# One place for the semaphore waits of the matmuls of an attention iteration

### What does this kernel compute?

```python
def _stick_breaking(q, k, v, q_pos, k_pos):
    z = einsum('bhqd,bhkd->bhqk', q, k) * (SB_HEAD_DIM ** -0.5)
    mask = k_pos[None, :] < q_pos[:, None]
    log_1m = where(mask, log_sigmoid(-z), 0.0)
    later = cumsum(log_1m, axis=-1, reverse=True) - log_1m
    a = where(mask, exp(log_sigmoid(z) + later), 0.0)
    return einsum('bhqk,bhkd->bhqd', a, v)
```

### What was edited?

Each operation gets a group. The key, triangle, ones and value products of one iteration share one. When the queue of an engine is emitted, the first operation of a group takes over the waits of all its members, the highest value per semaphore; the others find their values known and wait for nothing.

```diff
-    def op(self, eng, fn, reads=(), writes=(), dma_res=None):
+    def op(self, eng, fn, reads=(), writes=(), dma_res=None, grp=None):
         idx = len(self.ops)
         o = Op(idx, eng, fn, dma_res)
+        o.grp = grp
...
             known = {}
-            for o in by_eng.get(ename, []):
+            q = by_eng.get(ename, [])
+            for qi, o in enumerate(q):
                 need = {}
-                for d in o.deps:
-                    t = ops[d].ticket
-                    if t is None:
-                        continue
-                    sem, val = t
-                    k = id(sem)
-                    if k not in need or need[k][1] < val:
-                        need[k] = (sem, val)
+                srcs = [o]
+                if o.grp is not None and (qi == 0 or q[qi - 1].grp != o.grp):
+                    qj = qi + 1
+                    while qj < len(q) and q[qj].grp == o.grp:
+                        srcs.append(q[qj])
+                        qj += 1
+                for so_ in srcs:
+                    for d in so_.deps:
+                        t = ops[d].ticket
+                        if t is None:
+                            continue
+                        sem, val = t
+                        k = id(sem)
+                        if k not in need or need[k][1] < val:
+                            need[k] = (sem, val)
...
                 mm(zb.ap[0:nk, 0:T], KT3[hp0:hp0 + 64, p, n0:n0 + nk], qs3[hp0:hp0 + 64, p, 0:T], True, True,
-                   [KT.r, qs.r], [zb.r])
+                   [KT.r, qs.r], [zb.r], grp=cur_grp[0])
...
-                mm(cb.ap[0:nk, 0:T], tri.ap[0:nk, 0:nk], sps.ap[0:nk, 0:T], True, bi == 0, [tri.r, sps.r], [cb.r])
+                mm(cb.ap[0:nk, 0:T], tri.ap[0:nk, 0:nk], sps.ap[0:nk, 0:T], True, bi == 0, [tri.r, sps.r], [cb.r],
+                   grp=cur_grp[0])
                 if bi > 0:
                     sr = srun[(bi - 1) % 2]
-                    mm(cb.ap[0:nk, 0:T], ones.ap[0:128, 0:nk], sr.ap[0:128, 0:T], False, True, [ones.r, sr.r], [cb.r])
+                    mm(cb.ap[0:nk, 0:T], ones.ap[0:128, 0:nk], sr.ap[0:128, 0:T], False, True, [ones.r, sr.r], [cb.r],
+                       grp=cur_grp[0])
...
                 mm(ob.ap[0:64, 0:T], Vt3[0:nk, blk, h * 64:(h + 1) * 64], as_.ap[0:nk, 0:T],
-                   bi == 0, bi == nblk - 1, [Vt.r, as_.r], [ob.r])
+                   bi == 0, bi == nblk - 1, [Vt.r, as_.r], [ob.r], grp=cur_grp[0])
...
+            cur_grp = [None]
             for it in range(len(units) + len(stages) - 1):
+                cur_grp[0] = ("a2", sidx, it)
                 for sidx_, stf in enumerate(stages):
```

More of the change, by code:

```diff
@@ L41 @@
 class Op:
-    __slots__ = ("idx", "eng", "fn", "deps", "dma_res", "needs_inc", "ticket")
+    __slots__ = ("idx", "eng", "fn", "deps", "dma_res", "needs_inc", "ticket", "grp")
     def __init__(self, idx, eng, fn, dma_res):
@@ L51, in __init__ @@
         self.ticket = None
+        self.grp = None
 class Sched:
@@ L371, in dma, with mm @@
             S.op(q, fn, reads=reads, writes=writes, dma_res=res)
-        def mm(out_ap, lhsT, rhs, start, stop, reads, writes):
+        def mm(out_ap, lhsT, rhs, start, stop, reads, writes, grp=None):
             S.op("pe", lambda e: e.matmul(out_ap, lhsT=lhsT, rhs=rhs, start=start, stop=stop),
-                 reads=reads, writes=writes)
+                 reads=reads, writes=writes, grp=grp)
         def tr(out_ap, in_ap, ident_ap, reads, writes):
```

### Where does the old version spend its time?

How to read it: one execution, slowest core, us unless ns; L and a number is a source line. 1 busy time by engine, 2 the same in 40 slices (tenths; PEclk the granted TensorE clock), 3 DMA queues, 4 the chain that set the end, 5 groups by cost and what they waited for, 6 DMA issues and landing times.

```text
span 13466.3 us, 144276 instructions; the slowest of 8 cores (13345.6 to 13466.3 us)
## 1 busy us (share of the span) xinstructions
PE 8740.4 (65%) x29368; PEld 2841.1 (21%) x29368; DVE 6087.9 (45%) x8406; ACT 6691.1 (50%) x14091; POOL 3772.5 (28%) x3882
## 2 busy tenths in 40 slices
PE   4555555457788888847888888853565664566653
PEld 2222222211111121111111122122222222222221
DVE  2333333235555665635555666632344443444443
ACT  3333333246777877835668777844333323333332
POOL 0000000023444555633345555641111111111111
PEclk7666666655666777755556777765778887888886
DMA  3111111230000000040000000043001012000013
GB/s 88 49 48 42 49 48 47 58 37 20 16 16 16 1 16 13 1 45 32 16 16 1 16 16 13 1 38 105 29 19 38 19 34 19 24 26 32 22 35 14
DMA packets 578736, 396.89 MB, mean 29 GB/s; under 512 B 490880, under 2 KB 509440, under 8 KB 577888
## 3 DMA queue, kind: packets, MB, share of 16 engines
q1 hardware_dynamic: 376000, 361.97, 10.0%
q0 software_dynamic: 201888, 25.70, 3.0%
HBM read 293.68 MB, written 119.61 MB: 31 GB/s over the span
## 4 chain that ended last, share of the span: by engine, by line
PE 40%; DVE 21%; issue 13%; ACT 13%; DMA 6%; POOL 5%; DVEq 1%; ACTq 1%; POOLq 0%; SPq 0%
PE pb L374 39%; DVE arena L401 10%; DVE arena L391 7%; ACT arena L388 7%; ACT arena L406 5%; DVE arena L411 3%; POOL arena L391 3%; POOL arena L397 2%; PE tp L378 2%; DMA arena<-sbv_p 2%; ACT L388 1%; DMA arena<-h_scr 1%; DVE arena L395 1%; DMA arena<-cv 1%; DVEq L167 1%
## 5 line engine op out<-in xcount | busy, mean ns | idle before, releaser
L374 PE MATMUL pb<-arena 128*128 128x512 bf16 (+5 forms) x26828 | 8459.8, 445 | 2711.6 <-ACT arena L406 1223.8
L391 DVE TENSOR_TENSOR arena<-arena 128x512 bf16<-128x512 f32 (+7 forms) x4756 | 3640.7, 796 | 1741.2 <-ACT arena L388 819.9
L374 PEld LDWEIGHTS pb<-arena 128*128 128x128 bf16 (+3 forms) x26828 | 2628.2, 109 | 8460.4 <-issue 7464.8
L388 ACT ACTIVATE arena<-pb 128x512 f32<-128x512 f32 (+6 forms) x6063 | 3195.6, 560 | 1207.5 <-PE pb L374 976.4
L391 POOL TENSOR_TENSOR arena<-arena 128x512 bf16<-128x512 bf16 (+1 forms) x2424 | 2824.0, 1165 | 2863.2 <-PE pb L374 1953.6
L388 ACT ACTIVATE arena<-arena 128x512 bf16<-128x512 f32 (+8 forms) x3625 | 2204.9, 608 | 2573.1 <-DVE arena L401 1353.6
L401 DVE SCALAR_TENSOR_TENSOR arena<-arena 128x512 f32<-128x512 f32 (+4 forms) x1737 | 1314.2, 757 | 1276.2 <-POOL arena L397 1032.0
L378 PE MATMUL tp<-arena 128*128 128x128 bf16 (+2 forms) x2540 | 303.9, 280 | 1973.1 <-DVE arena L395 959.5
L406 ACT ACTIVATE arena<-pb 128x512 f32<-128x512 f32 (+8 forms) x1323 | 726.3, 549 | 1123.9 <-PE pb L374 1047.2
L397 POOL TENSOR_SCALAR arena<-arena 128x512 f32<-128x512 f32 (+2 forms) x836 | 643.4, 770 | 2221.0 <-ACT arena L406 2178.5
L411 DVE RECIPROCAL arena<-arena 128x1 f32<-128x1 f32 (+6 forms) x418 | 480.9, 1150 | 1632.0 <-ACT arena L388 1632.0
(11 more groups left out here) (19 smaller groups left out, 318.4 us busy)
## 6 DMA issues: line engine op xcount, KB each, us to landing
arena<-xp SPq DMA_DIRECT2D x128, 512.0 KB, 4.1
arena<-h_scr SPq DMA_DIRECT2D x128, 512.0 KB, 4.0
arena<-c_rope SPq DMA_DIRECT2D x64, 512.0 KB, 4.6
h_scr<-arena SPq DMA_DIRECT2D x64, 512.0 KB, 3.0
y_p<-arena SPq DMA_DIRECT2D x64, 512.0 KB, 2.9
arena<-w_up SPq DMA_DIRECT2D x32, 704.0 KB, 4.4
sbk_p<-arena SPq DMA_DIRECT2D x64, 256.0 KB, 2.3
sbv_p<-arena SPq DMA_DIRECT2D x64, 256.0 KB, 2.4
```

Of the source, the lines that this page charges most:

```text
L374: S.op("pe", lambda e: e.matmul(out_ap, lhsT=lhsT, rhs=rhs, start=start, stop=stop), reads=reads, writes=writes)
L388: S.op("act", lambda e: e.activation(out=out_ap, in_=in_ap, func=func, **kw), reads=reads, writes=writes)
L391: S.op(eng, lambda e: e.tensor_tensor(out=out_ap, in0=in0, in1=in1, op=op), reads=reads, writes=writes)
```

### How long did it take before?

| | |
|---|---|
| time, median of runs | 13,508.92 us (13,505.28 to 13,512.56) |
| profiled execution, its own time | 13,468.1 us |
| its span, slowest core | 13,466.3 us |
| PE / ACT / DVE / POOL busy | 65% / 50% / 45% / 28% |
| mean granted TensorE clock, core 4 | 0.697 of full speed |
| 5000 to 5500 us (attention): PE / ACT / DVE / POOL busy | 418.11 / 392.78 / 308.17 / 282.81 us of 500, clock 0.74 |

### Faster or slower?

New time over old: 1.0124, so slower.

The changed kernel takes 13,683.58 us, median of 11 runs (13,605.07 to 13,743.45), beside 13,504.36 us before: a ratio of 1.0124, 95% interval 1.0097 to 1.0151 (the two medians alone give 1.0133). It is slower by 1.2%, within 2%.

What follows compares the result with a forecast made beforehand. The prediction took PE to bound long heads, with no gain there; 128 head ends at 1.59 us lose 204 us, about half counted, +95 us, giving 13,600 us, between 13,390 and 13,800.

Steps and rivals of the forecast that it cites:

- No gain where PE works without a break: Unbroken PE stretches of long heads: removing satisfied waits gives nothing, since exposed loads go with the weights' shape; no gain expected.
- Long heads are bound by PE: Attention stage, long heads: sixteen matmuls take 8.36 us without a break, 2.09 us per iteration; other engines finish earlier.
- The strongest way to the other side: PE-bound iterations: two more loads pulled ahead, 0.24 us in some 2,000, about 480 us less; faster by over 2%: chance 0.09.
- Three products behind DVE at a head's end: Key product (0.58 us) and two triangle products (1.01 us) move behind DVE's reciprocal: 1.59 us at 128 heads, 204 us.
- About half: Whole kernel: about half of the 204 us lost at the heads' ends was taken as the net loss, +95 us.
- may lose a little: Masked blocks: some further waits of PE for DVE, of 184 summing to 199.4 us in 2,500 us, may lose a little.
- may be partly returned by a faster clock: PE's idle time: a faster clock may return part of it, against the loss; no size of its own given.

### Why was the prediction right, and where its sum was not?

The main cause of the 1.2% is the value product's wait for DVE, which now stands ahead of the key product. With that wait alone moved to the head of the iteration, the kernel took 1.0171 of the time before; with the other waits merged and this one left in its place, 0.9944. The two make 1.0171 x 0.9944 = 1.0114, beside 1.0124 measured for the whole change. Most of it is lost at the end of a head, while DVE works at the reciprocal: there PE now stands still for 5.18 us in one piece, and the time to the second key load behind the reciprocal grew by 0.94 us per head on average, some 121 us in 128 heads.

- **No gain where PE works without a break: right.** The prediction held that a satisfied wait keeps no load back, and that the exposed loads go with the shape of the weights. After the change the iteration takes 2.07 us as before, with each load in its old place. That three loads stay exposed is shown; that the shape of the weights is the reason was argued from the trace alone and not tested.
- **Long heads are bound by PE: only about half true.** At the lower level of TensorE's clock (granted 0.50, 1.2 GHz) they are, with 2.07 us per iteration. But in the kernel before only 544 of some 1,150 iterations in the middle of the heads ran at that level. At the higher one (1.00, 2.4 GHz) ACT and POOL's sums set the pace, mostly with 1.56 us. The sum had no term for that half.
- **The strongest way to the other side, loads pulled ahead for 480 us: did not happen.** A gain did come with the value product left out of the group (0.9944), but from the order of the engines at the end of a head, not from the loads.
- **Three products behind DVE at a head's end, 1.59 us each time, 204 us in all: right in mechanism, wrong in size.** Measured, from the reciprocal to the second key load, are +0.82 us in the 112 longer heads and +1.80 in the 16 shortest: 112 x 0.82 + 16 x 1.80 = 121 us. The step that failed is the one that took the moved work as lost in full. While the triangle and ones products ran early, they released one of POOL's sums into DVE's four operations, which took 3.56 us; moved behind DVE, they leave it alone, and the four take 2.58. That pays for these two products: with the key product alone on its old wait, the end of a long head took 6.48 us, before 6.42, with the whole change 7.24. What is left is the key product and 0.21 us that the sum did not have: three wait instructions behind DVE instead of one (0.33 us for 0.115 from the end of DVE's product to PE's load). So 1.59 + 0.21 - 0.98 makes about 0.8 us. In the shortest heads no sum of POOL stood there, nothing is paid back, and the 0.58 + 1.11 us of the moved products are lost in full.
- **"About half", 95 us: too low, and without a row behind it.** The cores' spans grew by 182 us on average. 149 of them lie in the prompt attention, and 10.6 in the sample stream's. Without the halving the 204 us would have come nearer to the 179 us between the two medians, but by luck: they were too large by 83 us, and lacked 36 us of the masked blocks and 27 us behind the attention.
- **Masked blocks "may lose a little": right, and it counts.** The last seven iterations of a head, in which DVE masks the next head's blocks, add 0.28 us per head, 128 x 0.28 = 36 us. With the value product's wait moved alone they add 1.04; with the waits for ACT and POOL moved too, most of that is gone.
- **Idle PE time "may be partly returned by a faster clock": in line with the counts, not proved.** The changed kernel has 81 iterations per core fewer at the lower clock level in its first trace (463 for 544), some 81 x (2.07 - 1.51) = 45 us. Those at the higher level became 0.08 us longer on average, 606 x 0.08 = 48 us, which goes with the moved waits for ACT and POOL: with the value product's wait moved alone they did not lengthen (1.44). So the middle of a head is as long as before.

The loss does not sit in one iteration. Merging the waits only in the one iteration per head that meets the reciprocal cost 0.58%; merging them everywhere but there gave nothing back (1.0142). That second kernel regained 0.94 - 0.31 = 0.63 us at each head's end, 81 us, but had 578 - 463 = 115 iterations more at the lower clock level than the changed one, 115 x (2.07 - 1.51) = 64 us; its last iterations cost more too. Removing and adding the same piece are not mirror images here: the count of iterations at the lower level moved each time against the pause. That the pause is what moves it follows from these counts alone and is not shown.

Open: the stages behind the attention, whose instructions are unchanged, took 26.8 us longer in the trace of the changed kernel (4,237.8 us for 4,211.0), and 4,234 to 4,248 in all but one of the experiments (4,204.5 with the value product on its own wait). That is a seventh of the loss, and single cores of one trace differ by up to 97 us there. No run isolates it.

### What carries over to other kernels?

An in-order queue that waits once for everything waits for the slowest producer: before waits are merged, look for the place where one of them is real (here behind a 3.35 us reciprocal), and leave the operation with that wait out of the group. Count the wait instructions that then follow it: each further one cost about 0.1 us here. What the other operations did early is not all lost or gained: see whom they released, and whether that work ran against the engine that was waited for. To find the cost of one wait, move it alone and leave it alone in two runs; here 1.0171 and 0.9944 hid in a net 1.0124.

### What did the runs show of the hardware?

- DVE's four operations at a head's end take 2.58 us, and 3.56 us with one more POOL sum of 1.15 us beside them; the one of them that meets this sum takes 1.66 us, the same operation alone 0.68. The Trainium skill, page "SBUF — State Buffer", section "SBUF: two separate sides", says that a DVE operation with two inputs in SBUF and a GpSimd operation exclude each other at a shared pair of ports; these numbers agree with it in direction.
- Each further wait instruction ahead of a matmul cost PE about 0.1 us. From the end of DVE's product to PE's next weight load the median was 0.115 us with one wait instruction, 0.22 with two (only the value product's wait moved) and 0.33 with three (the whole change), with that number of instructions in each of 672 heads.
- PE at work without a break stayed at the lower clock level: 14.48 of 14.50 us busy at a granted 0.50, right behind the pause. Kernels with one pause of over 5 us at each head's end had 437 to 478 iterations per core at that level, those with pauses of 1.99 to 3.40 us 544 to 578. The Trainium skill, page "TensorE: Matmul & The Clock Gate", section "HAM oscillation — how this bites in real kernels", has it that idle gaps of PE bring its clock down; by that the longer pause should have cost iterations at the lower level, and in these counts it went with fewer. Why the level rises when it does, no run here shows.
